# Delta-rule scan: cumulative decays laid along the free axis by a load from memory, instead of a product of ones with masked tables

**Profile.** How to read it: one execution, slowest core, us unless ns; L and a number is a source line. 1 busy time by engine, 2 the same in 40 slices (tenths; PEclk the granted TensorE clock), 3 DMA queues, 4 the chain that set the end, 5 groups by cost and what they waited for, 6 DMA issues and landing times. The chain is left out here.

```text
span 2912.1 us, 43435 instructions
## 1 busy us (share of the span) xinstructions
PE 2544.3 (87%) x17870; PEld 2010.8 (69%) x17870; DVE 1871.8 (64%) x1846; ACT 1390.3 (48%) x1353; POOL 1402.0 (48%) x589
## 2 busy tenths in 40 slices
PE   3885978899888999898798935999999999999998
PEld 1653856578756777676676724888888888888886
DVE  5455556466233333333545476899999999999997
ACT  4352245345222222222443323666767667666664
POOL 2231258422132233221442033977777777777775
PEclk7997889999989999999898967999999999999999
DMA  5432100113222222221552244999999999999995
GB/s 204 139 122 72 59 1 1 35 55 111 92 97 86 78 81 96 74 74 49 216 218 81 87 202 174 373 372 372 375 373 375 375 371 374 374 372 375 374 376 187
DMA packets 102925, 576.51 MB, mean 198 GB/s; under 512 B 9973, under 2 KB 45941, under 8 KB 74618
## 3 DMA queue, kind: packets, MB, share of 16 engines
q1 hardware_dynamic: 95290, 537.70, 48.7%
q0 software_dynamic: 4608, 16.78, 2.4%
q10 hardware_dynamic: 2880, 19.92, 1.8%
HBM read 530.85 MB, written 43.52 MB: 197 GB/s over the span
## 5 line engine op out<-in xcount | busy, mean ns | idle before, releaser
L2527 DVE TENSOR_TENSOR moe_w_low<-moe_w,moe_w_high_sb 128x3072 fp32r<-128x3072 f32 x189 | 910.6, 4830 | 92.9 <-ACT moe_w_high_sb L2480 92.9
L2372 POOL TENSOR_TENSOR moe_w_low<-moe_w,moe_w_high_sb 128x1024 fp32r<-128x1024 f32 (+1 forms) x192 | 769.2, 4064 | 401.0 <-ACT moe_w_high_sb L2480 399.6
L2480 ACT CAST moe_w_high_sb<-moe_w 128x4096 fp32r<-128x4096 f32 x192 | 699.3, 3642 | 157.3 <-PE ps L2401 144.7
L2401 PE MATMUL ps<-moe_w_high_sb,moe_xT_high 128*128 128x512 f32 x1024 | 404.8, 395 | 24.0 <-POOL moe_w_low L2372 19.8
L2401 PE MATMUL ps<-moe_w_high_sb,moe_xT_low 128*128 128x512 f32 x1024 | 399.9, 390 | 0.0
L2401 PE MATMUL ps<-moe_w_low,moe_xT_high 128*128 128x512 f32 x1024 | 399.7, 390 | 0.0
L2401 PEld LDWEIGHTS ps<-moe_w_high_sb,moe_xT_high 128*128 128x128 f32 x1024 | 192.8, 188 | 72.7 <-POOL moe_w_low L2372 31.2
L2401 PEld LDWEIGHTS ps<-moe_w_high_sb,moe_xT_low 128*128 128x128 f32 x1024 | 192.8, 188 | 40.9
L2401 PEld LDWEIGHTS ps<-moe_w_low,moe_xT_high 128*128 128x128 f32 x1024 | 192.9, 188 | 38.8
L2401 PE MATMUL ps<-moe_w_high_sb,moe_hiddenT_high 128*128 128x512 f32 x512 | 203.7, 398 | 0.0
L2401 PE MATMUL ps<-moe_w_high_sb,moe_hiddenT_low 128*128 128x512 f32 x512 | 199.7, 390 | 0.0
(11 more groups left out here) (393 smaller groups left out, 5276.9 us busy)
## 6 DMA issues: line engine op xcount, KB each, us to landing
moe_w<-w_experts SPq DMA_DIRECT2D x192, 2048.0 KB, 9.8
late_w_sb<-w_ada SPq DMA_DIRECT2D x32, 512.0 KB, 4.8
gdns_tiles<-gdn_tiles ACTq DMA_DIRECT2D x16, 1024.0 KB, 5.9
gate_logits<-gain_and_affinities SPq DMA_DIRECT2D x48, 256.0 KB, 2.1
mix_w_branch<-w_mix SPq DMA_DIRECT2D x16, 768.0 KB, 6.6
mix_sigmoids<-gate_logits SPq DMA_DIRECT2D x16, 768.0 KB, 4.4
w_ada_sb<-w_ada SPq DMA_DIRECT2D x8, 1024.0 KB, 12.2
gdn_w_in<-w_cols SPq DMA_DIRECT2D x16, 512.0 KB, 4.3
```

The source lines that it names most:

```text
L2372: g.tensor_tensor(wl[j % RING][:, a:], w[j % RING][:, a:], wh[:, j % SPLIT, a:].bitcast(F32), ALU.subtract).then_inc(s_lop, 1)
L2401: mm = nc.tensor.matmul(out, lhs(a, k), rhs(b, k), start=(first and n == 0 and m == 0), stop=(last and n == len(ks) - 1 and m == 2))
L2480: nc.scalar.copy(wh[:, j % SPLIT, :], w[j % RING][:]).then_inc(s_hi, 1)
L2527: v.tensor_tensor(wl[j % RING][:, 0:DVE_COLS], w[j % RING][:, 0:DVE_COLS], wh[:, j % SPLIT, 0:DVE_COLS].bitcast(F32), ALU.subtract).then_i ...
```

**Starting point.**

| | us |
|---|---|
| median of 3 runs | 2910.92 |
| lowest and highest | 2908.06, 2916.13 |
| the profiled execution | 2913.89 |
| its span | 2912.1 |
| TensorE busy in it | 2544.3 (87%) |
| VectorE, ScalarE, GpSimd busy | 1871.8, 1390.3, 1402.0 |

**Computes.**

```python
gb = jnp.cumsum(blocks(g), axis=-1)
diff = gb[..., :, None] - gb[..., None, :]
decay = jnp.where(incl, jnp.exp(jnp.where(incl, diff, 0.0)), 0.0)
k_beta = kb * betab[..., None]
a_mat = jnp.where(strict, jnp.einsum('nbhid,nbhjd->nbhij', k_beta, kb) * decay, 0.0)
t_mat = unit_lower_inverse(a_mat)
...
qk = jnp.einsum('nbhid,nbhjd->nbhij', qb, kb) * decay

def step(s, inp):
    q_c, k_c, u_c, w_c, qk_c, g_c = inp
    v_new = u_c - w_c @ s
    o = (q_c * jnp.exp(g_c)[..., None]) @ s + qk_c @ v_new
    g_last = g_c[..., -1:]
    s = s * jnp.exp(g_last)[..., None] + jnp.einsum(
        'bhcd,bhce->bhde', k_c * jnp.exp(g_last - g_c)[..., None], v_new)
    return s, o
```

**Modification.** The sixteen pieces of `gb` are stored to DRAM during `gdn_project`, from the queue of ScalarE, one value (4 bytes) at a time. In the scan one load for each tile and direction brings 2 KB to each of the 128 partitions. The product with ones, its masked table and its waits go, the differences and `E` read the loaded tile, and ScalarE issues the next load behind `E`.

```diff
+    s_rs = core.sem("gdng_rows_stored")
...
+            sp.wait_ge(s_rs, 256)
...
                 if c == 2:
                     act.wait_ge(s_gb, 2)
+                    for d in range(2):
+                        for c in range(2):
+                            for h in range(GH):
+                                act.dma_start(core.gb_dram[d, :, c, h, :].rearrange("t j -> j t"),
+                                              G.gb[GC * c:GC * c + GC, :, 4 * d + h],
+                                              allow_slow_non_contiguous=True).then_inc(s_rs, 16)
                     nc.scalar.activation(t1[:], G.gb[:], ACT.Exp).then_inc(s_e, 1)
...
+    s_rows = [core.sem(f"gdns_rows{d}") for d in range(2)]
...
-        rows_full = sb("rows_full", [P, 2, GH, GC])
+        rows = sb("rows", [P, 2, GH, GC])
...
                 if s:
                     pe.wait_ge(q["rest"], 2 * s)
-                    pe.wait_ge(q["state_kept"], 1 + 2 * s)
...
-                pe.wait_ge(q["rows_full"], s + 1)
-                mmul(bank(d, 1), ones, rows_full[d][:].rearrange("p c h j -> p (c h j)"), start=True, stop=True)
...
-                        pe.wait_ge(S[d]["exp_rows"], s + 1)
...
             def make_diffs(s, d):
                 q, t = S[d], tile_of(s, d)
-                dve.wait_ge(q["grams"], s + 1)
+                dve.wait_ge(s_rows[d], 16 * (s + 1))
                 for c in BOTH:
-                    op = v.tensor_tensor(diff[d][HALF[c], :, :], heads(bank(d, 1)[HALF[c], 256 * c:256 * c + 256]),
+                    op = v.tensor_tensor(diff[d][HALF[c], :, :], rows[d][HALF[c], c],
                                          cols(G.gb, t, d, GC)[HALF[c]], ALU.subtract)
...
             def make_A(s, d):
                 q = S[d]
+                dve.wait_ge(q["grams"], s + 1)
...
-                nc.scalar.activation(E[d][:].rearrange("p c h j -> p (c h j)"), bank(d, 1), ACT.Exp).then_inc(q["exp_rows"], 1)
+                nc.scalar.activation(E[d][:], rows[d][:], ACT.Exp).then_inc(q["exp_rows"], 1)
+                if s + 1 < NT:
+                    act.wait_ge(q["exp_rows"], s + 1)
+                    load_rows(s + 1, d)
...
+            def load_rows(s, d):
+                act.dma_start(rows[d][:].rearrange("p c h j -> p (c h j)"),
+                              core.gb_dram[d, tile_of(s, d)].rearrange("c h j -> (c h j)").unsqueeze(0).broadcast_to([P, 2 * GH * GC]))\
+                    .then_inc(s_rows[d], 16)
+
+            for d in BOTH:
+                load_rows(0, d)
...
-                    if s:
-                        pool.wait_ge(q["grams"], s)
-                    for c in BOTH:
-                        op = g.tensor_tensor(rows_full[d][:, c], wide(tri_full[:, d, c]), cols(G.g, t, d, GC), ALU.mult)
-                    op.then_inc(q["rows_full"], 1)
...
+        core.gb_dram = dram("gdn_decay_rows", [2, NT, 2, GH, GC])
```

More of the change, by code:

```diff
@@ L1382, in gdn_scan @@
     LEVELS = 6
-    names = dict(rows_full=1, grams=1, diffs=1, exp_D=1, exp_DT="latent", exp_rows=1, beta_mask=1, A=1, qkd="latent", A_turned=1,
+    names = dict(grams=1, diffs=1, exp_D=1, exp_DT="latent", exp_rows=1, beta_mask=1, A=1, qkd="latent", A_turned=1,
                  PT=LEVELS - 1, Pk=LEVELS - 1, X=LEVELS, powers=LEVELS, scaled=1, qe="latent", ks=2, rest=2,
@@ L1413, in gdn_scan @@
         St = sb("S", [P, 2, GH, P])
-        rows_full = sb("rows_full", [P, 2, GH, GC])
+        rows = sb("rows", [P, 2, GH, GC])
         E = sb("E", [P, 2, GH, GC])
         block = ctx.enter_context(nc.Block())
-        ident, ones = core.k("ident"), core.k("ones")
+        ident = core.k("ident")
         md, mdt, strict = (core.k(n).rearrange("p (d j) -> p d j", d=2) for n in ("md", "mdt", "strict"))
@@ L1846, in _ @@
             g = nc.gpsimd
-            tri_full = core.k("tri128").rearrange("p (d c j) -> p d c j", d=2, c=2)
             def gate_low(g):
```

**After the run.** Run time went up by 0.9%.

The kernel became slower: 2939.72 us (2937.14 to 2941.21, 4 runs) against 2911.83 us for the kernel before (2908.06 to 2916.13, 4 runs). The ratio is 1.009, 95% interval 1.0077 to 1.0104.

What follows compares the result with a forecast made beforehand. The prediction took TensorE to bound the kernel in both the scan and the projection. From 2911 us it took off 29 us gained in the scan and added 9 us for the stores: 2891 us, range 2876 to 2926 us.

Steps and rivals of the forecast that it cites:

- The queue fills and ScalarE stands: At the projection's sixteen stores: if the queue is full, ScalarE stands and TensorE loses over 20 us; chance one in three.
- the expected loss: In the projection: TensorE's loss to the sixteen stores, allowing for a full queue, put near 11 us.
- strongest way to the slower side: In the projection: 4-byte pieces written at half rate, 54 us, hold ScalarE; TensorE loses about 50 us, giving 2932 us.
- the only row at hand: Profile row for the stores' landing: a 64 KB load, 1024 pieces of 64 bytes, 2.7 us; estimated 27 us for all.
- the likeliest case: At the projection's sixteen stores: TensorE loses 5 to 10 us.
- Sixteen issues, 8 us, of which TensorE has 3 in hand: 5 us lost: In the projection, ahead of ScalarE's PSUM copy: four issues took 1.92 us, so sixteen about 8; TensorE loses 5 us.
- The removed products give 22 us, because TensorE is the bound: In the scan: two products with ones in each of ten steps, about 1.1 us each, go; 22 us gained.
- The differences begin earlier, 5 us: In the scan: VectorE starts during TensorE's small products, so TensorE's 11.5 us wait for the result shrinks; 5 us gained.
- The sum for the scan, 29 us: Scan gain: 22 us from products, 5 from earlier differences, 2 from GpSimd's saved work at the start.
- The loads of rows cost no wait: In the scan: the loads are issued a whole step ahead and cost no wait.
- GpSimd's saved work gives some 2 us at the start: In the scan: GpSimd's saved work is off the path, except for some 2 us at the start.

**Why the prediction was wrong.**

The forecast was 2891 us, 20 us faster; the measured time is 2940 us, 28 us slower, outside the range of 2876 to 2926 us.

The main cause: the sixteen stores of single 4-byte values hold ScalarE at their issues for 38 us (37.98 us in the trace, six issues at 0.69 us and then one of 16.18 us), in the middle of the projection, where TensorE needs ScalarE's copy out of PSUM at once and stands 37.0 us for it. Those stores alone, added to the kernel before, took 2956.14 us, 42 us more than before. With the same sixteen stores to the same places made of 160 pieces of 256 bytes instead of 10,240 of 4 bytes, the changed kernel took 2912.46 us, 27 us less.

Of the 49 us between forecast and result, some 30 lie in the loss (39 us and not 9) and some 13 in the gain of the scan (16 us and not 29); the rest lies outside these two stretches. With the loss alone put right the sum would be 2911 - 29 + 39 = 2921 us, still inside the range: it took both errors to leave it.

Point by point:

- **The queue fills and ScalarE stands.** The forecast named this, gave it one chance in three, and put the whole loss at 9 us in its sum, where its own steps give 5 us for the issues and 11 us as the expected loss; no row gives the 9. The trace after has 39 us. This is the step that failed first. Its strongest way to the slower side had 50 us for it and 2932 us as the time; the loss was 39 us, and the time came out higher even so, because the gain in the scan was too large in the sum. The landing time of the only row at hand, 64-byte pieces of a load (1024 in 2.7 us, 27 us for 10,240), was an estimate already above the slack of ScalarE, and the likeliest case should have followed from it: 27 us of work in a queue whose depth is unknown, ahead of an engine with no slack. The estimate was low as well: the sixteenth store was issued at 651.96 us and landed 15.7 us later, 53 us after the first was issued at 614.64 us, and the DMA engines were busy all the time that ScalarE was held (share 1.03 at 15 GB/s). The Trainium skill, "DMA: Bandwidth & Descriptors", section "Rules for kernel authors", says that a strided last dimension lowers to one descriptor per element and should be rearranged. The trace agrees: the kernel after has 10,176 more DMA packets under 512 B than the kernel with whole rows (20,789 and 10,613), and 2.5 KB of single values landed after 16.9 us.
- **Sixteen issues, 8 us, of which TensorE has 3 in hand: 5 us lost.** The 8 and the 5 were too small, and the 3 too large. Even with pieces that held nothing up, sixteen issues took 12.46 us (0.74 us from one to the next, not 0.48), and TensorE stood 11.2 us for them, so it had 1.3 us in hand. With those issues moved to SyncE's queue the kernel took 2897.83 us, 13 us less than with them on ScalarE (the two compared through the kernel before on each chip: ratios 0.9950 and 0.9995). The trace of before had the answer: ScalarE's copy out of PSUM began at 613.61 us, while the instruction ahead of it (from 613.45 us, 0.25 us long) was still ending, with no idle time between them, so ScalarE had no pause ahead of the copy into which issues could have gone.
- **The removed products give 22 us, because TensorE is the bound.** Wrong. With whole rows stored and products of the same size put back, the kernel took 2914.26 us instead of 2912.46 us, a difference inside the uncertainty. TensorE was busy 421 of 450 us, but in most steps it also stood for the result of the differences (16 times in the trace of before, 9.6 us in all); without the products it comes to that point sooner and stands there (11.3 us over the scan, 2.0 us with the products). Beside that the granted clock is lower: 0.97 without the products and 0.98 with them, and 0.95 where TensorE stands most.
- **The differences begin earlier, 5 us.** Right in mechanism, far too small. With whole rows stored, and the differences put back behind the small products, the kernel took 2935.25 us instead of 2912.46 us, so the earlier start is worth 23 us there, more than all of the scan's gain of 16 us. The step from the end of one tile to the first turned matrix of the next is a chain from the differences on VectorE through ScalarE and GpSimd to TensorE (ScalarE stood 65.4 us for the differences over the scan of before and 44.6 us after). What counted was that this chain no longer begins behind TensorE's small products; whether the product with ones stood ahead of those as well made next to no difference. The 11.5 us that the forecast read as the wait for the differences, and hoped to shrink, became 12.7 us.
- **The sum for the scan, 29 us, was 16 us in the trace after.** The counted terms were added as if they were independent. They aren't. Between the same two marks the scan takes 577 us in the kernel before (differences behind the small products, products with ones), 557 us with early differences and products, 558 us with early differences and no products, and 582 us with late differences and no products. The kernel before differs from the last also in what its differences read (PSUM and not SBUF).
- **The loads of rows cost no wait.** Right but for the first step: VectorE stood 4.1 us in all for them, while TensorE stood for its first tiles (14.2 us).
- **GpSimd's saved work gives some 2 us at the start.** The trace of before has TensorE standing 18.5 us for GpSimd's first masked table, the trace after 14.9 us for the tiles that come from memory, 3.6 us less. No run separates this.

What stays open: why the seventh issue is held. The likeliest reading is that the queue is full, because six stores in a row go through and the holds come while the DMA engines are fully busy, but no view shows how full a queue is. The 4-byte stores were not tried from SyncE; that a load of 512 KB from SyncE's queue landed after 23.8 us instead of 3.2 us among them speaks against their being harmless there. Open as well is how far the VectorE operations that GpSimd now stretches (0.90 us instead of 0.49 us on average) take from the gain. The traces show the overlap and the longer wait behind it in single steps; no run took GpSimd's work away from it. The lower clock is likewise only seen beside longer idle time of TensorE, not separated from it.

**What to carry to other kernels.**

A DMA of many tiny pieces is not only slow to land: here, from the seventh store in a row on, it also stopped the engine that issued it, and all the compute that this engine owed to others, and it slowed the loads of the other queue. Count the pieces, and look at what the issuing engine has to do next and who waits for it; put issues on an engine that has nothing due (worth 13 us here for the whole rows). A high busy share of TensorE does not mean that removing its work shortens the kernel: find the chain that ends last in each step, and price the change by what it does to the start of that chain.

**What the runs showed of the hardware that was not expected.**

- Stores of 640 pieces of 4 bytes were issued at 0.69 us each for the first six; the seventh took 16.18 us (in the kernel after). With only six of them no issue was held (4.50 us for all).
- Ten rows of 256 bytes were no cheaper to issue than 640 single values in the first six stores: 0.74 us against 0.69 us. SyncE's issues of whole tiles in the same stretch took 0.33 to 0.38 us, and ScalarE's four at the start of the scan 0.45 to 0.76 us (in the kernel after).
- While ScalarE was held, the granted clock of TensorE fell to 0.58 on average (1.2 GHz for most of it), and it was still 0.71 over the first 10 us after. The projection got 39.4 us longer, 1.0 us of it for two issues in the scan, while TensorE stood 37.0 us; the lower clock may account for part of the rest. The same rows have the DMA engines' busy share (1.03 and 1.29):

```profile
614.60:652.60 38.00, 3.62 (x24) 2.74 (x22) 1.60 (x4) 0.21 (x1) 0.00 (x0) 0.58 1.03 15
652.60:662.60 10.00, 7.27 (x32) 6.18 (x33) 6.62 (x4) 6.35 (x9) 3.33 (x1) 0.71 1.29 25
```

- The pieces held up the other queue's traffic: a load of 512 KB issued between them landed after 23.8 us instead of 3.2 us.
- With the products gone and the differences still late, the scan was longer than before (583 us against 578 us), at a granted clock of 0.95 against 0.97. That the missing products did it isn't shown: these differences read SBUF, where they took 584 ns on average instead of 422 ns, and the maximum behind them 647 ns instead of 491 ns.
